# Expert items of 32 rows in four column groups, and expert weights in transfers of 2 MB

### Which function is being tuned?

```python
def moe(h, w_router, b_router, w_up, b_up, w_down, b_down):
    xf = h.reshape(N, D_)                      # 256 x 1024
    logits = jnp.dot(xf, w_router) + b_router  # 32 experts
    vals, idx = lax.top_k(logits, TOP_K)       # 4 of 32
    gate = jax.nn.softmax(vals, axis=-1)
...
    def expert_block(args):
        xb, eb = args
        up = jnp.dot(xb, w_up[eb]) + b_up[eb]              # 1024 -> 2048
        glu, lin = jnp.split(up, 2, axis=-1)
        glu = jnp.minimum(glu, SWIGLU_LIMIT)
        lin = jnp.clip(lin, -SWIGLU_LIMIT, SWIGLU_LIMIT)
        act = glu * jax.nn.sigmoid(SWIGLU_ALPHA * glu) * (lin + 1.0)
        return jnp.dot(act, w_down[eb]) + b_down[eb]       # 1024 -> 1024
...
    out = jnp.zeros((N + 1, D_), h.dtype).at[row_tok].add(yb * row_gate[:, None])
    return out[:N]
```

### What was edited?

An item holds at most 32 rows, in four column groups of 32 with 256 output columns each. Weights come in six transfers of 2 MB for each expert; a partition takes two neighbouring rows, which are 16 KB in a row of up weights and 8 KB of down weights, through three waiting buffers of 2 MB; GpSimd still copies 1 MB at a time. The rows of the input and of the activation are therefore turned with a column step of 2, so that even and odd rows match the weights. The clamp of the linear half is done in PSUM, and several small tiles move onto constants that are no longer needed. Ahead of the stage, lists of items run over eight blocks of 32 instead of four of 64.

The diff, cut to its core:

```diff
-CAP = 64
+CAP = 32
+GROUPS = 128 // CAP
+WIDE = 1024 // GROUPS
...
 SLOTS, SLOT = 13, 2048
-ANTE, ANTE_AT = 5, 12 * SLOT
-ROUND = ANTE
+DOUBLE = 2 * SLOT
+ANTE, ANTE_AT = 3, 12 * SLOT
+EXPERT_DOUBLES = 6
...
-        anteroom = lambda j: mem[:, ANTE_AT + SLOT * j:ANTE_AT + SLOT * (j + 1)]
-        waiting_tile = lambda g: anteroom(g % ANTE) if g % ANTE < ANTE - 1 else last_tile[:]
-        waiting_slab = lambda g, j: waiting_tile(g) if j < CHUNKS else waiting_tile(g).rearrange("p (a n) -> p a n", n=D)
+        anteroom = lambda j: mem[:, ANTE_AT + DOUBLE * j:ANTE_AT + DOUBLE * (j + 1)] if j < ANTE - 1 else last_double[:]
+        ring_double = lambda j: mem[:, DOUBLE * j:DOUBLE * (j + 1)]
+        as_double = lambda tile, j: tile if j < 4 else tile.rearrange("p (b n) -> p b n", b=2)
...
-        FIRST = [1, 2, 3, 4, 8, 9, 10, 11, 5, 6, 7, 0]
-
-        def expert_slab(e, j):
-            if j < 8:
-                return ring[:, j, :], w_up[0, e, P * j:P * j + P, :]
-            r = 2 * P * (j - 8)
-            return slab(j, 2, D), w_down[0, e, r:r + 2 * P, :].rearrange("(a p) n -> p a n", p=P)
+        FIRST = [4, 5, 1, 2, 3, 0]
+
+        def expert_double(e, j):
+
+            if j < 4:
+                return w_up[0, e, 2 * P * j:2 * P * j + 2 * P, :].rearrange("(p a) n -> p (a n)", a=2)
+            r = 4 * P * (j - 4)
+            return w_down[0, e, r:r + 4 * P, :].rearrange("(b p a) n -> p b (a n)", b=2, a=2)
 
         def sync_experts(sp):
             for j in FIRST:
-                if j < EARLY_SLOTS:
-                    sp.wait_ge(*early_used(max(n for n in range(N_EARLY) if n % EARLY_SLOTS == j)))
-                elif j == EARLY_SLOTS:
+                if j < EARLY_SLOTS // 2:
+                    for slot in (2 * j, 2 * j + 1):
+                        sp.wait_ge(*early_used(max(n for n in range(N_EARLY) if n % EARLY_SLOTS == slot)))
+                elif j == EARLY_SLOTS // 2:
                     sp.wait_ge(s["qk_ready"], 4)
                     sp.wait_ge(s["cmp_out"], 1)
                     sp.wait_ge(s["pv_made"], PAIRS)
-                dst, src = expert_slab(0, j)
-                sp.dma_start(dst, src).then_inc(slot_in[j], 16)
+                sp.dma_start(as_double(ring_double(j), j), expert_double(0, j)).then_inc(slot_in[2 * j], 16)
             sp.wait_ge(s["x1_turned"], 4)
             sp.wait_ge(s["h2_rows"], 4)
-            for j in range(EXPERT_SLABS):
+            for j in range(EXPERT_DOUBLES):
                 if j >= ANTE:
-                    sp.wait_ge(ante_copied, EXPERT_SLABS + (j + 1 - ANTE))
-                sp.dma_start(waiting_slab(j, j), expert_slab(1, j)[1]).then_inc(ante_in[j % ANTE], 16)
-            with sp.Fori(2, E - ROUND + 1, ROUND) as e:
-                for m in range(ROUND):
-                    for j in range(EXPERT_SLABS):
-                        g = EXPERT_SLABS * (m + 1) + j
-                        sp.wait_ge(ante_copied, EXPERT_SLABS * e + EXPERT_SLABS * m + (j + 1 - ANTE))
-                        sp.dma_start(waiting_slab(g, j), expert_slab(e + m, j)[1]).then_inc(ante_in[g % ANTE], 16)
+                    sp.wait_ge(ante_copied, EXPERT_SLABS + 2 * (j - ANTE) + 2)
+                sp.dma_start(as_double(anteroom(j % ANTE), j), expert_double(1, j)).then_inc(ante_in[j % ANTE], 16)
+            with sp.Fori(2, E) as e:
+                for j in range(EXPERT_DOUBLES):
+                    sp.wait_ge(ante_copied, EXPERT_SLABS * e + 2 * (j - ANTE) + 2)
+                    sp.dma_start(as_double(anteroom(j % ANTE), j), expert_double(e, j)).then_inc(ante_in[j % ANTE], 16)
 
         def gpsimd_experts(pool):
 
             pool.sem_inc(ante_copied, EXPERT_SLABS)
             pool.wait_ge(s["table_ready"], 1)
 
-            def copy_in(g, j, arrived, before):
-                pool.wait_ge(ante_in[g % ANTE], arrived)
-                pool.wait_ge(expert_used, EXPERT_SLABS * before + (j + 1))
-                pool.sem_inc(ante_free, 1)
-                pool.tensor_copy(ring[:, j, :], waiting_tile(g)).then_inc(ante_copied, 1)
+            def copy_in(j, arrived, before):
+                pool.wait_ge(ante_in[j % ANTE], arrived)
+                for half in range(2):
+                    k = 2 * j + half
+                    pool.wait_ge(expert_used, EXPERT_SLABS * before + (k + 1))
+                    pool.sem_inc(ante_free, 1)
+                    pool.tensor_copy(ring[:, k, :], anteroom(j % ANTE)[:, SLOT * half:SLOT * half + SLOT]).then_inc(ante_copied, 1)
 
             one = pool.value_load(table[0:1, 2, 0:1], min_val=1, max_val=ITEMS)
-            for j in range(EXPERT_SLABS):
-                copy_in(j, j, 16 * (j // ANTE + 1), one)
-            with pool.Fori(0, (E - 2) // ROUND) as n:
-                for m in range(ROUND):
-                    before = pool.value_load(table[0:1, 2, bass.ds(n * ROUND + (m + 1), 1)], min_val=1, max_val=ITEMS)
-                    for j in range(EXPERT_SLABS):
-                        g = EXPERT_SLABS * (m + 1) + j
-                        copy_in(g, j, n * (16 * EXPERT_SLABS) + 16 * (g // ANTE + 1), before)
+            for j in range(EXPERT_DOUBLES):
+                copy_in(j, 16 * (j // ANTE + 1), one)
+            with pool.Fori(0, E - 2) as n:
+                before = pool.value_load(table[0:1, 2, bass.ds(n + 1, 1)], min_val=1, max_val=ITEMS)
+                for j in range(EXPERT_DOUBLES):
+                    copy_in(j, n * 32 + 32 + 16 * (j // ANTE + 1), before)
 
         def tensor_pass(pe, q):
             mm, tp, ident = pe.matmul, pe.transpose, C["ident"]
 
             def arrived(j, i, e):
-                return (slot_in[j], 16 * (filled_before(j) + 1)) if type(i) is int else (ante_copied, EXPERT_SLABS * e + (j + 1))
+                return (slot_in[j - j % 2], 16 * (filled_before(j - j % 2) + 1)) if type(i) is int else (ante_copied, EXPERT_SLABS * e + (j + 1))
 
             def gather(i):
 
                 pe.wait_ge(q["sel_ready"], i + 1)
                 for t in range(TT):
-                    for half in range(2):
-                        ins = mm(bankG[CAP * half:CAP * half + CAP, :], psel[:, t, :], h2[:, t, 512 * half:512 * half + 512],
+                    for g in range(GROUPS):
+                        ins = mm(bankG[CAP * g:CAP * g + CAP, 0:WIDE], psel[:, t, :], h2[:, t, WIDE * g:WIDE * g + WIDE],
                                  start=(t == 0), stop=(t == 1))
                 ins.then_inc(q["gathered"], 1)
...
             def scatter(i, done):
 
                 pe.wait_ge(q["y_rows"], i + 1)
                 pe.wait_ge(q["pg_rows"], i + 1)
-                for k in range(4):
-                    for half in range(2):
-                        bank = pb[4 + 2 * half + k // 2]
-                        r = slice(CAP * half, CAP * half + CAP)
-                        ins = mm(bank[:, S * (k % 2):S * (k % 2) + S], ye[r, P * k:P * k + P], pgt[r, :],
+                for k in range(WIDE // P):
+                    for g in range(GROUPS):
+                        r = slice(CAP * g, CAP * g + CAP)
+                        ins = mm(pb[4 + g][:, S * k:S * k + S], ye[r, P * k:P * k + P], pgt[r, :],
                                  start=False, stop=False, skip_group_check=True)
                 ins.then_inc(done, 1)
 
             def up(i, e, halfway=None):
                 pe.wait_ge(q["hot_ready"], i + 1)
                 pe.wait_ge(q["u_free"], i + 1)
+                pe.wait_ge(q["x_rows"], i + 1)
+                pe.sem_inc(item_begun, 1)
                 for b, bank in ((1, bankU1), (0, bankU0)):
-                    if b == 0:
-                        pe.wait_ge(q["x_rows"], i + 1)
-                    for half in range(2):
+                    for g in range(GROUPS):
                         r = slice(E * b, E * b + E)
-                        ins = mm(bank[CAP * half:CAP * half + CAP, :], hot[r, :], bup[r, 512 * half:512 * half + 512], start=True, stop=False)
+                        ins = mm(bank[CAP * g:CAP * g + CAP, 0:WIDE], hot[r, :], bup[r, WIDE * g:WIDE * g + WIDE], start=True, stop=False)
                 ins.then_inc(q["bias_used"], 1)
                 for k in range(CHUNKS):
                     if halfway and k == CHUNKS // 2:
                         halfway()
                     pe.wait_ge(*arrived(k, i, e))
                     for b, bank in enumerate((bankU0, bankU1)):
-                        for half in range(2):
-                            a = D * b + 512 * half
-                            ins = mm(bank[CAP * half:CAP * half + CAP, :], xe[:, k, :], ring[:, k, a:a + 512], start=False, stop=(k == CHUNKS - 1))
+                        for g in range(GROUPS):
+                            a = D * b + WIDE * g
+                            ins = mm(bank[CAP * g:CAP * g + CAP, 0:WIDE], xe[:, k, :], ring[:, k, a:a + WIDE], start=False, stop=(k == CHUNKS - 1))
                     ins.then_inc(expert_used, 1)
...
```

(98 more changed lines are left out.)

### What did one profiled run look like?

The page is one execution under the profiler, slowest core; times in us unless marked ns, Lnnn a source line. Parts: engine busy times, 40 slices in busy tenths (PEclk is TensorE's granted clock), DMA queues, the critical chain, the costliest instruction groups (busy, mean ns, idle before and its releaser), DMA issues.

```text
span 2007.7 us, 27189 instructions
## 1 busy us (share of the span) xinstructions
PE 1935.9 (96%) x9937; PEld 1182.1 (59%) x9938; DVE 634.2 (32%) x1337; ACT 403.6 (20%) x975; POOL 730.4 (36%) x401
## 2 busy tenths in 40 slices
PE   7999989999999999999999998999999999999999
PEld 5788743333333333333333334877888888788887
DVE  1573642323323232333232223473101016520100
ACT  1222432222122121221122123252000012510000
POOL 0000027777776777777767773000000000000000
PEclk8989989999999999999999999999999999999999
DMA  9793579999999999999999999432443552344430
GB/s 309 220 306 127 208 300 385 416 418 418 417 419 387 417 419 417 417 419 417 417 398 410 418 419 346 154 127 84 139 123 87 177 185 80 120 152 130 116 101 21
DMA packets 245904, 553.94 MB, mean 276 GB/s; under 512 B 16560, under 2 KB 178722, under 8 KB 212946
## 3 DMA queue, kind: packets, MB, share of 16 engines
q1 hardware_dynamic: 236336, 547.96, 72.5%
q10 hardware_dynamic: 8946, 3.87, 0.8%
q0 software_dynamic: 560, 1.25, 0.3%
HBM read 551.98 MB, written 1.06 MB: 275 GB/s over the span
## 4 chain that ended last, share of the span: by engine, by line
PE 63%; DMA 23%; POOL 6%; DVE 4%; issue 1%; ACT 1%; SPq 0%; POOLq 0%; ACTq 0%; DVEq 0%
PE bank L1825 17%; DMA ring_and_columns<-in_w_up_dram 13%; PE bank L1553 8%; PE bank L2057 8%; POOL ring_and_columns L1491 6%; DMA ring_and_columns<-in_w_down_dram 5%; PE bank L1574 4%; PE bank L1830 4%; PE bank L1152 4%; DMA anteroom_last<-in_w_up_dram 3%; DMA anteroom_last<-in_w_down_dram 3%; PE bank L1840 2%; PE bank L1411 1%; PE bank L1946 1%; PE bank L1158 1%
## 5 line engine op out<-in xcount | busy, mean ns | idle before, releaser
L1491 POOL COPY ring_and_columns<-ring_and_columns 128x2048 f32<-128x2048 f32 x298 | 575.4, 1936 | 267.4 <-PE bank L1553 119.5
L1553 PE MATMUL bank<-ring_and_columns,x_expert 128*64 128x512 f32 x2176 | 480.0, 596 | 7.5 <-POOL ring_and_columns L1491 7.5
L1553 PEld LDWEIGHTS bank<-ring_and_columns,x_expert 128*64 128x64 f32 x2176 | 152.2, 137 | 332.9 <-issue 291.0
L1825 PE MATMUL bank<-ring_and_columns 128*128 128x272 f32 (+1 forms) x1536 | 342.4, 386 | 0.0
L1825 PEld LDWEIGHTS bank<-ring_and_columns 128*128 128x128 f32 x1536 | 291.8, 190 | 49.9
L1574 PE MATMUL bank<-ring_and_columns,act_t_e 128*64 128x512 f32 x1088 | 242.4, 598 | 6.8 <-DVE act_t_e L1674 6.8
L1574 PEld LDWEIGHTS bank<-ring_and_columns,act_t_e 128*64 128x64 f32 x1088 | 77.8, 137 | 149.5 <-issue 142.5
L2057 PE MATMUL bank<-ffn_act,ring_and_columns 128*128 128x272 f32 (+1 forms) x704 | 158.1, 386 | 0.0
L1491 POOL COPY ring_and_columns<-anteroom_last 128x2048 f32<-128x2048 f32 x74 | 143.6, 1941 | 38.2 <-DMA anteroom_last<-in_w_up_dram 19.6
L2057 PEld LDWEIGHTS bank<-ffn_act,ring_and_columns 128*128 128x128 f32 x704 | 133.7, 190 | 22.8
L1666 DVE TENSOR_SCALAR pass_work<-bank 128x512 f32<-128x512 f32 x34 | 23.5, 691 | 374.3 <-PE bank L1553 374.3
(11 more groups left out here) (504 smaller groups left out, 1820.2 us busy)
## 6 DMA issues: line engine op xcount, KB each, us to landing
ring_and_columns<-in_w_up_dram SPq DMA_DIRECT2D x207, 1024.0 KB, 10.1
ring_and_columns<-in_w_down_dram SPq DMA_DIRECT2D x103, 1024.0 KB, 10.3
anteroom_last<-in_w_up_dram SPq DMA_DIRECT2D x49, 1024.0 KB, 10.1
ring_and_columns<-in_w_gu_dram SPq DMA_DIRECT2D x44, 1024.0 KB, 5.6
ring_and_columns<-in_w_in_dram SPq DMA_DIRECT2D x33, 1024.0 KB, 10.7
anteroom_last<-in_w_down_dram SPq DMA_DIRECT2D x25, 1024.0 KB, 10.3
ring_and_columns<-in_w_ada_dram SPq DMA_DIRECT2D x24, 1024.0 KB, 10.9
ring_and_columns<-in_w_down_dram SPq DMA_DIRECT2D x32, 704.0 KB, 5.9
```

The lines of the kernel that those rows point to most:

```text
L1491: pool.tensor_copy(ring[:, j, :], waiting_tile(g)).then_inc(ante_copied, 1)
L1553: ins = mm(bank[CAP * half:CAP * half + CAP, :], xe[:, k, :], ring[:, k, a:a + 512], start=False, stop=(k == CHUNKS - 1))
L1825: ins = mm(bank[:, 0:columns], w[:, k, P * m:P * m + P], src[:, k, 0:columns], start=(k == 0), stop=(k == CHUNKS - 1))
```

### What were the times without the change?

| what | value |
|---|---|
| median of 3 executions | 2011.7 us (2007.71 to 2017.32) |
| span of the profiled execution | 2007.7 us |
| TensorE busy | 1935.9 us (96%) |
| GpSimd busy | 730.4 us (36%) |
| VectorE, ScalarE busy | 634.2 us (32%), 403.6 us (20%) |
| HBM read | 551.98 MB, 275 GB/s over the span |
| chain that ended last | TensorE 63%, transfers 23%, GpSimd 6%, VectorE 4% |

### Faster or slower?

New time over old: 1.0091, so slower.

The changed kernel took 2031.2 us (2027.29 to 2036.55), the kernel before 2012.1 us: ratio 1.0091, 95% interval 1.0064 to 1.0119. It is slower by 0.9%, against a forecast of 1990 us. The profiled execution has a span of 2025.5 us beside 2007.7 us.

What follows compares the result with a forecast made beforehand. Transfers were to bound the expert stage: from 266.0 us, 926 us for 390 MB plus 18 us of losses, data landing near 1210 us, then some 10 us; ending near 1220 us, 20 us sooner, giving 1990 us (1965 to 2018).

Steps and rivals of the forecast that it cites:

- the tail: End of the expert stage: after the last data near 1210 us, some 10 us of work, where 18 us were needed before.
- that TensorE leaves the limit: Expert stage: TensorE falls from 29.4 us an expert to 22 to 28 us, below the transfer's 30.1 us.
- the rate: Weight transfers in the expert stage: longer runs of bytes lift them a little, to 421 GB/s, 926 us for 390 MB.
- the start loses less, because the first item frees its slabs sooner: Start of the expert stage: a smaller loss, counted with the three-item experts' buffer waits as 18 us for both.
- the experts with three items: Expert stage: these experts hold the three 2 MB buffers; with the loss at the start, 18 us for both.
- The way to the other side that the prediction named: Expert stage: 58 or more items, or 20 us each; TensorE over 31 us an expert, 2040 us; slower given 0.14.

### Why was the prediction wrong?

An item is one expert with at most 32 of its tokens. The weights land in waiting buffers and are copied from there into a ring, and a place in the ring is free for the next expert's weights only when the last item of the present expert has used it.

The main cause: with items of 32 rows three experts held the ring longer than 6 MB of waiting buffers cover, and the weight transfers stood still for 53 us in place of 22, 31 us more than before. The transfers' own rate gave back half of it, and the tail took 2.7 us more, so the kernel lost 0.9%.

- Right: that TensorE leaves the limit. The forecast was 7.3 us for an up product and 15 to 17 us for an item; measured were 7.11 and 14.3 us. It gave 44 to 54 items; there were 47. The 57 ns of an instruction with 32 weight columns and 256 moving columns, read from another stage of the kernel before, became 7.11 us / 128 = 55.5 ns. The Trainium skill, page "TensorEngine Tiling (Array Packing)", section "Key Properties", says that tiles of the array work independently and in parallel; the trace agrees, since with the same 256 moving columns an instruction on the whole array takes 85.5 us / 384 = 223 ns of busy time (second block), and one in the four column groups of the down product 184.5 us / 3008 = 61 ns.
- Right, and somewhat low: the rate. 421 GB/s were forecast, 425 measured, against 418 before. With items of 64 rows and the transfers of 2 MB alone the kernel took 1998.2 us beside 2012.8 us for the kernel before in the same series, 0.9% faster, and the transfers paused for 17 us: this half of the change is a gain, and the items of 32 rows brought the 36 us of pauses beyond that.
- Wrong, and the step that failed: "the start loses less, because the first item frees its slabs sooner", with 18 us for all pauses together, where 53 us were measured. The prediction counted the items and did not ask which experts have several. The first expert has 48 rows, one item of 64 before and two of 32 now. With one item the places come free from the start of its only up product; with two, only from the start of the second. So the first copy started at 298.7 us instead of 282.9 us. The second item began 22.0 us after the first, against 14.3 us in the middle of the stage; the granted clock was 0.62 from 266 to 284 us, and products that are needed once stand between the two. By then the three buffers had been full since about 280.5 us, an estimate from the first issue at 265.7 us and 14.8 us for 6 MB at 425 GB/s, and from 284 to 302 us the transfers moved 2 GB/s. With the first two experts exchanged, so that one with 5 rows came first, and every item still there, the kernel took 2020.2 us, 12 us less by the ratios to the kernel before.
- Wrong in size: the experts with three items, which the prediction did name inside its 18 us. Three buffers of 2 MB are 6 MB, some 14.8 us at 425 GB/s. A second item of 14.3 us fits behind that, and a third does not: from 600 to 650 us the transfers ran at 307 GB/s, which is 50 x (1 - 307/425) = 13.9 us of pause, and near 1055 us it came again. Without these two items, their rows left out, the kernel took 2004.7 us beside 2012.8 us for the kernel before; without nine second items in the middle it took 2033.4 us, as if nothing had been removed.
- Wrong in size: the tail. "The last copies and half an item", some 10 us, were 21.3 us, because the last expert also has two items (45 rows), and the second starts only when the first has used the last weights. These errors account for the whole miss in the stage: 35 us of pauses and 11 us of tail too many, less 8 us for the better rate, make the 38 us by which the stage ended later (1258 us) than forecast (1220 us).
- The way to the other side that the prediction named, too many items or items of 20 us on TensorE, did not happen. The time ended there by another way: TensorE had idle time in the stage and the transfers paused all the same. With one item for each expert, the rows past 32 left out, the time was 1969.4 us, which shows what the transfers allow when no item holds the ring and one short item stands at the end.

Not tried: a buffer deep enough for a third item, and releasing the ring's places in another order.

### What carries over to other kernels?

When an engine becomes faster per piece but the pieces become more, ask which piece releases the buffers, and compare the time that a buffer is held with what the prefetch covers: here 14.8 us of buffers hid one additional item of 14.3 us in the middle of the stage, let a second one through nearly in full (28 us for two experts), and did not cover even one at the start, where the buffers were full before it began. An average over the stage (21 us of TensorE against 29.6 us of transfers for an expert) can't show this; the first and last piece and the longest runs have to be looked at by themselves. Two changes in one should be priced, and timed, one by one: here one gave 0.9% and the other took about twice that.

### What did the runs show of the hardware?

Reads from HBM went from 418 GB/s with 8 KB and 4 KB of neighbouring bytes to a partition to 425 or 426 GB/s with 16 KB and 8 KB; the transfers grew from 1 to 2 MB in the same step, and no run tells the two apart. TensorE's granted clock fell in stretches in which it waited for slabs, to 0.90 in the changed kernel from 350 to 500 us, and to 0.80 on average over the stage with one item for each expert, beside 1.00 and 0.99 in the same stretches before, and was 1.00 from 600 to 650 us around a third item, where TensorE was busy for 48.81 of 50 us. No cost of the lower clock shows where the transfers set the time: the fastest of these kernels had the lowest clock.
